# A mixture of experts adds its rows onto the tokens' sums by an indirect transfer instead of storing them and gathering two a token

## The chip, the core and the metric

The kernel runs on one core of a Trainium2 chip, as one program in one launch. The metric is the device time of an execution in microseconds. Three executions of the kernel before took 2960.57, 2951.2 and 2957.2 us, a median of 2957.2 us. The engines are PE (TensorE), DVE (VectorE), ACT (ScalarE), POOL (GpSimd) and SP (SyncE). ACT, POOL and SP also issue transfers.

## What is computed

One layer of a streaming encoder: modulated normalisation, two recurrent mixers side by side, an output projection, and then a mixture of experts, in float32. There are 2176 tokens (2048 of a prompt, 8 streams of 16) of width 1024. The change touches the mixture of experts alone:

```python
grp = argmax(g_logits); p_grp = softmax(g_logits)[grp]          # one of 4 groups
top_v, top_i = lax.top_k(e_logits of that group, 2)             # 2 of its 8 experts
gates = p_grp * softmax(top_v)
hdn = silu(xb @ wg[e]) * (xb @ wu[e])                           # wg, wu: 1024 x 512
yb  = (hdn @ wd[e]) * gate[:, None]                             # wd: 512 x 1024
y   = zeros.at[buf_tok].add(yb)                                 # each token: the sum of its two rows
x   = x + g2 * y ;  out = rmsnorm(x, final_norm_w)
```

## The kernel before

The program has four parts, one after the other, with a barrier of all engines between them: `project`, `recur`, `merge` and `experts`.

**Merge** goes over 17 tiles of 128 tokens. It projects the mixers' output, adds the residual (stored as `x1`), normalises (stored as `h2`) and routes each token: two experts and two gates. SyncE writes zeros over all of `y_rows`, three tiles of rows for each tile of tokens (`t["y_rows"]`, line 2081), and loads the weights of the first two experts.

**Planning** (the head of `experts`). Each assignment of a token to an expert gets a row: experts one after another, each rounded up to whole blocks of 32 rows, with at least two blocks for an expert. VectorE works out the row numbers, and two tables of ones and zeros, `is_block` and `is_place`, in four groups of eight or nine assignments (lines 2506 to 2515). PE multiplies them, group by group (line 2687), and so turns the lists round: for every block, which token is in each of its 32 places. `rows[:, g]` then holds for 128 partitions the row numbers of quarter rows in `h2`: partition 32q + i is quarter q (256 values) of the block's token i. There are 150 blocks in this run.

**The block loop** runs over blocks of 32 tokens, in pairs. Its steps for block g:
- POOL gathers the block's tokens, 128 rows of 256 values, from `h2` into `xg` (lines 2648 to 2651), two blocks ahead. Two buffers.
- DVE turns them (`turn_x`, line 2539) into `xT`.
- PE makes gate and up (`gate_up`, line 2699, 32 matmuls, 64 in the profile as each goes in two passes) and then `down` of the block before (line 2710).
- ACT makes the sigmoid (line 2598), DVE the product `hid` (lines 2551, 2553), and turns it (line 2556).
- DVE copies the block before out of PSUM (`keep_y`, line 2535) into `y0` or `y1`. It waits until the store from that buffer has landed.
- ACT stores it, four transfers of 32 rows of 1 KB (`store_y`, line 2589), into `y_rows`. This stands behind the sigmoid in ACT's own order.
- SP loads the next expert's weights as soon as the last block of an expert has been read: gate and up, 2 MB each, then down, 2 MB (`load_expert`, line 1989). During the first twelve pairs it also loads a tile of `x1` (line 2419), so 12 of 17 are kept.

Each engine runs its own list in order, and the waits between them are semaphores.

**The last stage** goes over the 17 tiles. POOL gathers for each token its two rows of `y_rows` (line 2660). ACT scales the first by its gate (`scale`, line 2610), DVE adds the second times its gate (line 2570) and multiplies by the modulation (line 2574). PE adds `x1` and the result in PSUM by means of an identity matrix (lines 2759, 2763). ACT takes the sum of squares and the root, DVE normalises (line 2564), SP stores the tile. The last five tiles of `x1` are loaded when the last block's matmuls are done (line 2430).

## Time and profile before

| what | value |
|---|---|
| three executions | 2951.2, 2957.2, 2960.57 us |
| the profiled execution, its own time | 2960.53 us |
| its span (first to last instruction) | 2958.6 us |
| PE / DVE / ACT / POOL busy over the span | 92 / 51 / 29 / 12% |
| granted TensorE clock, mean over the span | 0.968 |
| read from / written to device memory | 411.77 / 165.60 MB |

A row of the profile names a line of the kernel, an engine, an operation and the tiles written and read (`out<-in`, buffer numbers left out, so `moe_y` is `y0` or `y1` and `scratch_h` is `h2`). "Idle before" is the time that the engine stood still just ahead of it, and behind the arrow is what ended this. In a timeline row, `x4` means that four such operations are merged into one row. DMA share is the mean busy share of the 16 DMA engines. The queue q1 carries what SP issues, q10 what ACT issues, and q0 what POOL issues.

### The profile page before, as it was taken

The numbers are of one execution on the slowest core, as the hardware profiler recorded it, in microseconds if no ns is written. First come the engines' busy times: TensorE is split into PE (matmuls) and PEld (weight loads), VectorE is DVE, ScalarE is ACT, GpSimd is POOL, SyncE is SP. The second block draws the span as 40 slices with busy tenths as digits, with TensorE's granted clock in tenths as the row PEclk, the third lists the DMA queues.
The fourth block names the chain that finished last, engine by engine and source line by source line (L and its number), as shares of the span: only waits on it lengthen the run. The fifth ranks groups of instructions, "written<-read, shape, count | busy, mean of one in ns | idle before, by whom it ended". The sixth has DMA issues, their size and how long they took to land. (4 is left out here: it accounts for less than half of the span.)

```text
span 2958.6 us, 80057 instructions
## 1 busy us (share of the span) xinstructions
PE 2727.0 (92%) x33313; PEld 1714.7 (58%) x33314; DVE 1521.0 (51%) x3704; ACT 847.7 (29%) x1747; POOL 351.7 (12%) x477
## 2 busy tenths in 40 slices
PE   6998999999999989999999699976999999999988
PEld 2432445455454547887878455543666667666753
DVE  3246356556666656777777445454333333333328
ACT  2347334333444433444444222220000000000006
POOL 0000000000000000211213000001122222222223
PEclk9999999999999989999999799997999999999999
DMA  8641024223232286665563586571798668778768
GB/s 300 215 151 43 31 91 136 92 101 128 101 122 92 94 262 155 163 187 157 151 180 117 171 289 224 221 277 62 274 377 325 238 252 328 277 293 321 294 211 342
DMA packets 307723, 580.29 MB, mean 196 GB/s; under 512 B 56494, under 2 KB 240742, under 8 KB 292168
## 3 DMA queue, kind: packets, MB, share of 16 engines
q1 hardware_dynamic: 257544, 486.12, 46.4%
q0 software_dynamic: 18736, 70.27, 6.7%
q10 hardware_dynamic: 31248, 21.08, 2.4%
q8 instruction: 150, 2.46, 0.3%
q14 instruction: 45, 0.37, 0.0%
HBM read 411.77 MB, written 165.60 MB: 195 GB/s over the span
## 5 line engine op out<-in xcount | busy, mean ns | idle before, releaser
L523 PE MATMUL pj_P<-normed,pj_wc 128*128 128x448 f32 (+2 forms) x1600 | 594.9, 519 | 0.9 <-ACT pj_stage L656 0.9
L2699 PE MATMUL moe_PG<-wgu,moe_xT 128*32 128x256 f32 x9600 | 557.1, 381 | 37.0 <-DVE moe_hid L2553 18.3
L2699 PEld LDWEIGHTS moe_PG<-wgu,moe_xT 128*32 128x32 f32 x9600 | 381.4, 110 | 192.7 <-issue 61.7
L523 PEld LDWEIGHTS pj_P<-normed,pj_wc 128*128 128x128 f32 x1600 | 295.8, 190 | 259.6 <-issue 243.6
L2710 PE MATMUL moe_PTY<-wd,moe_hT 128*32 128x256 f32 x4800 | 295.2, 379 | 4.5 <-DVE moe_hT L2556 4.4
L2598 ACT ACTIVATE moe_sg<-moe_PG 128x128 f32<-128x128 f32 x150 | 41.6, 277 | 828.2 <-PE moe_PG L2699 648.7
L2539 DVE STREAM_TRANSPOSE moe_xT<-moe_xg 128x256 f32<-128x256 f32 x151 | 98.6, 653 | 321.8 <-PE moe_PG L2699 315.6
L2132 PE MATMUL merge_PO<-merge_w,merge_mT 128*128 128x512 f32 x544 | 239.7, 599 | 0.8 <-DMA merge_w<-in_w_out 0.5
L2710 PEld LDWEIGHTS moe_PTY<-wd,moe_hT 128*32 128x32 f32 x4800 | 193.3, 110 | 75.3 <-DVE moe_hT L2556 7.6
L2638 POOL DMA_INDIRECT moe_xg<-scratch_h,moe_row x152 | 148.2, 975 | 570.9 <-DVE moe_xT L2539 562.5
L2132 PEld LDWEIGHTS merge_PO<-merge_w,merge_mT 128*128 128x128 f32 x544 | 102.6, 191 | 125.2 <-issue 124.5
L2535 DVE COPY moe_y<-moe_PTY 128x256 f32<-128x256 f32 x151 | 64.0, 424 | 186.7 <-DMA scratch_y_rows<-moe_y 145.8
L444 PE MATMUL pj_P<-pj_wt,normed 128*128 128x512 f32 x272 | 120.4, 596 | 0.0
L282 POOL DMA_DIRECT2D pj_wc<-in_w_in x20 | 17.6, 883 | 676.7 <-PE pj_P L525 640.0
L554 PE MATMUL pj_P<-pj_wt,normed 128*128 128x512 f32 x208 | 92.7, 599 | 0.0
L1808 DVE COPY_PREDICATED re_Y<-re_const,re_P 128x256 f32<-128x256 uint32 x166 | 64.4, 441 | 52.4 <-PE re_P L1339 49.8
L908 DVE SCALAR_TENSOR_TENSOR pj_lf<-pj_P,pj_z 128x448 f32<-128x448 f32 (+1 forms) x20 | 12.2, 611 | 151.4 <-ACT pj_z L715 151.4
L677 ACT ACTIVATE pj_rk<-pj_P,pj_keep_mu 128x448 f32<-128x448 f32 (+1 forms) x60 | 35.5, 601 | 184.2 <-DVEq L950 91.6
L838 DVE SCALAR_TENSOR_TENSOR pj_hk<-normed,pj_prm,pj_hk 128x512 f32<-128x512 f32 x96 | 65.5, 745 | 39.7 <-ACT pj_hk L639 39.4
L2246 DVE TENSOR_TENSOR merge_x<-merge_PO,merge_maps 128x1024 f32<-128x1024 f32 x17 | 20.8, 1225 | 124.8 <-PE merge_PO L2132 124.8
L444 PEld LDWEIGHTS pj_P<-pj_wt,normed 128*128 128x128 f32 x272 | 50.7, 192 | 58.3 <-issue 58.3
L958 DVE TENSOR_TENSOR pj_hk<-pj_hk 128x224 f32<-128x224 f32 (+2 forms) x240 | 71.6, 375 | 2.9
(428 smaller groups left out, 4007.3 us busy)
## 6 DMA issues: line engine op xcount, KB each, us to landing
wgu<-in_w_gate SPq DMA_DIRECT2D x32, 2048.0 KB
wgu<-in_w_up SPq DMA_DIRECT2D x32, 2048.0 KB
wd<-in_w_down SPq DMA_DIRECT2D x32, 2048.0 KB
scratch_y_rows<-merge_zeros SPq DMA_DIRECT2D x51, 512.0 KB, 5.0
scratch_hk<-pj_hk SPq DMA_DIRECT2D x16, 1344.0 KB, 5.8
normed<-scratch_hk SPq DMA_DIRECT2D x32, 640.0 KB, 8.0
re_hkf<-scratch_hk SPq DMA_DIRECT2D x32, 640.0 KB
scratch_y_rows<-moe_y ACTq DMA_DIRECT2D x604, 32.0 KB
```

Source lines behind the costliest of these rows:

```text
L444: ins = eng.matmul(P[2 + m % 2][:, :], hT_cols(m)[:, k, :], wt[:, k, :], start=(k == 0), stop=(k == KD - 1))
L523: ins = eng.matmul(bank[:, 0:wp], wc[:, j, k, :], hT[:, k, k0:k0 + wp], start=(k == 0), stop=(k == KD - 1), skip_group_check=True)
L554: ins = eng.matmul(PQ[:, :], rows[:, k, :], wt[:, k, :], start=(k == 0), stop=(k == KD - 1))
L838: ins = eng.scalar_tensor_tensor(out, before, prm[:, p:p + 1], out, ALU.mult, ALU.add)
L958: step(eng.tensor_tensor(d, d, s, ALU.mult))
L1808: eng.copy_predicated(every_other(Y[lv - 1], g), level_mask(C_LEVEL_T, lv).bitcast(U32).unsqueeze(1).to_broadcast([128, 4, CH]), heads(src ...
L2132: ins = eng.matmul(PO[:, half, :], mT[:, n % 2, k, :], w[:, k, 512 * half:512 * half + 512], start=(k == 0), stop=(k == KD - 1))
L2535: eng.tensor_copy(y[p][:, :], PY[:, :]).then_inc(ev("y_kept"), 1)
L2539: eng.transpose(xT[:, :, :], xg[p][:, :].rearrange("p (i k) -> p k i", k=KD)).then_inc(ev("xT_made"), 1)
L2638: eng.indirect_dma_start(xg[p][:, :], None, t["h2"].rearrange("t (q c) -> (t q) c", q=4), bass.IndirectOffsetOnAxis(ap=row[:, p:p + 1], ax ...
L2699: ins = eng.matmul(PG[32 * q:32 * q + 32, 0, 0:256].rearrange("p (a b) -> p a b", a=2), xT[:, k, :], wgu[p][:, :, k, 128 * q:128 * q + 128 ...
L2710: ins = eng.matmul(PY[32 * n:32 * n + 32, :], hT[:, k, :], wd[p][:, k, 256 * n:256 * n + 256], start=(k == 0), stop=(k == KE - 1))
```

## The change

Blocks' rows are no longer stored in a buffer of their own. A tensor `acc` (one row a token, and 32 spare ones ahead) is zeroed in `merge`, and each block's rows are added onto it by an indirect transfer of GpSimd with `compute_op=ALU.add`. The gate is multiplied in ahead of that, in the product `hid`; the planning makes for this a second table `gate_rows` beside `rows`, by the same kind of matmuls. Empty places point at the spare rows. The last stage loads each tile of `acc` by a plain transfer. All 17 tiles of `x1` are loaded in the loop; their room overlaps the planning's tables.

```diff
@@ merge, SyncE: zeros
-                for part in range(3):
-                    eng.dma_start(t["y_rows"][ds(at_tile(i, n) * 3 + 128 * part, 128), :], zeros[:, :]).then_inc(ev("zeros_out"), 16)
+                    for name in ("h2", "acc"):
+                        eng.dma_start(t[name][0:BLOCK, :], zeros[0:BLOCK, :]).then_inc(ev("zeros_out"), 16)
+                eng.dma_start(t["acc"][ds(at_tile(i, n) + BLOCK, 128), :], zeros[:, :]).then_inc(ev("zeros_out"), 16)
@@ experts, SyncE
-                with eng.Fori(1, 1 + N_KEPT) as i:
+                with eng.Fori(1, N_EXPERTS // 2) as i:
                     load_pair(i)
                     eng.dma_start(x1[:, ds(i - 1, 1), :].rearrange("p a n -> p (a n)"), t["x1"][ds(i * 128 - 128, 128), :]).then_inc(ev("x1_in"), 16)
...
-                eng.wait_ge(ev("y_made"), total(eng) + 1)
-                for n in range(N_KEPT, NT):
-                    eng.dma_start(xs[n], t["x1"][128 * n:128 * n + 128, :]).then_inc(ev("rest_in"), 16)
+                eng.wait_ge(ev("scattered"), total(eng) * 16 + 32)
+                for n in range(NT):
+                    eng.dma_start(added[n], t["acc"][BLOCK + 128 * n:BLOCK + 128 * n + 128, :]).then_inc(ev(f"added_in{n}"), 16)
@@ experts, VectorE: planning
                     eng.sem_inc(ev("places_ready"), 1)
+                    step(eng.tensor_tensor(gate_place[:, a, :], gate_place[:, a, :],
+                                           gates[:, :, :].rearrange("p a b -> p (a b)")[:, a].unsqueeze(2).to_broadcast([128, n_a, BLOCK]), ALU.mult))
+                    eng.sem_inc(ev("gates_placed"), 1)
...
                 eng.sem_inc(ev("rows_ready"), 1)
+                eng.wait_ge(ev("gates_made"), 1)
+                step(eng.tensor_copy(of_gates[:, :], PH[:, 1, 0:MAX_BLOCKS + 1]))
+                eng.sem_inc(ev("gates_kept"), 1)
+                eng.wait_ge(ev("gates_spread"), 1)
+                step(eng.tensor_copy(gate_rows[:, :], PG[:, 1, 0:MAX_BLOCKS + 1]))
+                eng.sem_inc(ev("gate_rows_ready"), 1)
@@ experts, VectorE: block loop
                     eng.wait_ge(ev("y_made"), g)
-                    eng.wait_ge(ev(f"y{p}_out"), stored * 64 + 64)
+                    eng.wait_ge(ev("y_free"), g)
                     eng.tensor_copy(y[p][:, :], PY[:, :]).then_inc(ev("y_kept"), 1)
...
-                        eng.tensor_tensor(hid[:, :], sg[:, :], PG[:, 0, 128:256], ALU.mult).then_inc(ev("hid_ready"), 1)
+                        eng.wait_ge(ev("gate_row_ready"), g + 1)
+                        eng.scalar_tensor_tensor(hid[:, :], sg[:, :], gate_row[:, p:p + 1], PG[:, 0, 128:256], ALU.mult, ALU.mult).then_inc(ev("hid_ready"), 1)
@@ experts, VectorE: last stage
-                    eng.wait_ge(ev("scaled"), n + 1)
-                    eng.scalar_tensor_tensor(a, b, gates[:, n, 1:2], a, ALU.mult, ALU.add).then_inc(ev("rows_summed"), 1)
-                    eng.wait_ge(ev("rows_summed"), n + 1)
+                    eng.wait_ge(ev(f"added_in{n}"), 16)
@@ experts, ScalarE
-                    for n in range(4):
-                        eng.dma_start(t["y_rows"][ds(g * BLOCK, BLOCK), 256 * n:256 * n + 256], y[p][32 * n:32 * n + 32, :]).then_inc(ev(f"y{p}_out"), 16)
@@ experts, GpSimd
+                def scatter(p):
+                    eng.sem_inc(ev("scatter_begun"), 1)
+                    eng.indirect_dma_start(t["acc"].rearrange("t (q c) -> (t q) c", q=4), bass.IndirectOffsetOnAxis(ap=to_row[:, p:p + 1], axis=0), y[p][:, :], None,
+                                           compute_op=ALU.add).then_inc(ev("scattered"), 16)
...
                         eng.wait_ge(ev("xT_made"), i * 2 + (p + 1))
                         gather(p)
+                        eng.wait_ge(ev("hid_ready"), i * 2 + (p + 1))
+                        eng.tensor_copy(gate_row[:, p:p + 1], gate_rows[:, ds(i * 2 + p, 1)]).then_inc(ev("gate_row_ready"), 1)
+                        eng.wait_ge(ev("scattered"), i * 32 + (16 * p + 16))
+                        eng.sem_inc(ev("y_free"), 1)
+                        eng.tensor_copy(to_row[:, 1 - p:2 - p], rows[:, ds(i * 2 + p, 1)]).then_inc(ev("to_row_ready"), 1)
+                        eng.wait_ge(ev("to_row_ready"), i * 2 + (p + 2))
+                        eng.wait_ge(ev("y_kept"), i * 2 + (p + 2))
+                        scatter(1 - p)
@@ experts, TensorE: planning
+                def gates_of(g):
+                    eng.wait_ge(ev("gates_placed"), g + 1)
+                    for n in range(*PLACE_GROUPS[g]):
+                        q = n % 4
+                        ins = eng.matmul(PH[32 * q:32 * q + 32, 1, 0:MAX_BLOCKS + 1], gate_place[:, n, :], is_block[:, n, :], start=(n < 4), stop=(n >= NA - 4))
...
                 for g, (a0, a1) in enumerate(PLACE_GROUPS):
+                    if g > 1:
+                        gates_of(g - 2)
```

GpSimd, the loop over pairs of blocks (two blocks a turn), before:

```order
L2648 ISA
L2648 COPY moe_row<-moe_rows 128x1
L2649 REGISTER_ALU
L2650 REGISTER_ALU
L2638 DMA moe_xg<-scratch_h,moe_row 128x256
L2648 ISA
L2648 COPY moe_row<-moe_rows 128x1
L2649 REGISTER_ALU
L2638 DMA moe_xg<-scratch_h,moe_row 128x256
```

and after the change, for the first block of a turn (`moe_to_row` holds the row numbers of the block that is added, `moe_gate_row` its gates):

```order
L2660 COPY moe_row<-moe_rows 128x1
L2662 REGISTER_ALU
L2640 DMA moe_xg<-scratch_h,moe_row 128x256
L2665 ISA
L2665 COPY moe_gate_row<-moe_gate_rows 128x1
L2666 ISA
L2668 REGISTER_ALU
L2668 COPY moe_to_row<-moe_rows 128x1
L2669 REGISTER_ALU
L2645 DMA scratch_acc<-moe_y,moe_to_row 8832x256
```

A second copy with its wait, and a third with the scatter, now stand between one gather and the next.

TensorE, the planning's matmuls, from the counts of assignments to the first block, before:

```order
L2675 MATMUL moe_PG<-moe_member,table_const 128x512
L2676 MATMUL moe_PG<-moe_member,table_const 128x32
L2680 MATMUL moe_PTY<-moe_member,table_const 128x510
L2680 MATMUL moe_PTY<-moe_member,table_const 128x34
L2687 MATMUL moe_PH<-moe_is_block,moe_is_place 32x201 x34
L2690 MATMUL moe_PG<-moe_of_quarters,moe_quarters 128x201
```

and after, where the tables lie in one tile `moe_tiles`, line 2713 makes the row numbers and line 2703 the gates:

```order
L2713 MATMUL moe_PH<-moe_tiles 32x201 x17
L2703 MATMUL moe_PH<-moe_tiles 32x201 x9
L2713 MATMUL moe_PH<-moe_tiles 32x201 x9
L2703 MATMUL moe_PH<-moe_tiles 32x201 x8
L2713 MATMUL moe_PH<-moe_tiles 32x201 x8
L2716 MATMUL moe_PG<-moe_of_quarters,moe_quarters 128x201
L2703 MATMUL moe_PH<-moe_tiles 32x201 x17
L2720 MATMUL moe_PG<-moe_of_gates,moe_quarters 128x201
```

Seventeen matmuls of the gates now stand among the place groups, and seventeen and the last one behind the row numbers, ahead of the first block.

## Rows read from the trace of the kernel before

**Rows 1.** Windows of block loop, last stage, inside a weight burst: us, busy, clock, DMA, GB/s

```profile
2034.00:2872.00 838.00, 798.80 (x14400) 572.41 (x14400) 285.50 (x752) 41.59 (x150) 174.45 (x301) 1.00 0.73 282
2872.00:2958.60 86.60, 66.69 (x136) 25.95 (x136) 62.33 (x51) 46.58 (x86) 34.22 (x34) 0.86 0.87 339
2503.97:2520.67 16.70, 15.55 (x286) 10.94 (x276) 5.34 (x15) 0.83 (x3) 3.47 (x6) 1.00 1.01 424
```

**Rows 2.** Chain that ended last: start us, us, what; one block, last-stage tiles

```profile
2385.89 3.45 PE moe_PG L2699 x64
2389.34 1.73 PE moe_PTY L2710 x32
...
2901.80 1.98 PE moe_PTY L2763 x4
...
2949.72 1.95 PE moe_PG L2763 x4
```

**Rows 3.** Timeline, first gather: start, us, engine, line, operation [idle before <-releaser]

```profile
2031.21 1.07 POOL L2638 DMA_INDIRECT moe_xg<-scratch_h,moe_row  x1 [0.92 <-POOL moe_row L2641]
...
2034.09 0.64 DVE L2539 STREAM_TRANSPOSE moe_xT<-moe_xg 128x256 f32<-128x256 f32 x1 [4.11 <-DMA moe_xg<-scratch_h,moe_row]
...
2034.78 2.79 PE L2699 MATMUL moe_PG<-wgu,moe_xT 128*32 128x256 f32 x24 [5.26 <-DVE moe_xT L2539]
```

**Rows 4.** Timeline, last kept blocks and last stage

```profile
2867.02 0.42 DVE L2535 COPY moe_y<-moe_PTY 128x256 f32<-128x256 f32 x1 [0.51 <-PE moe_PTY L2710]
...
2869.97 0.42 DVE L2535 COPY moe_y<-moe_PTY 128x256 f32<-128x256 f32 x1 [2.23 <-PE moe_PTY L2710]
...
2877.22 1.28 ACT L2604 ACT_TABLE_LOAD   x1 [11.65 <-DMA scratch_y_rows<-moe_y]
...
2888.43 3.78 PE L2763 MATMUL moe_PTY<-wgu,table_const 128*128 128x512 f32 x4 [7.43 <-DVE wgu L2574]
...
2897.98 1.88 PE L2763 MATMUL moe_PH<-wgu,table_const 128*128 128x512 f32 x4
...
2899.70 1.88 PE L2759 MATMUL moe_PTY<-moe_x,table_const 128*128 128x512 f32 x4
```

**Rows 5.** Waits in the block loop: who waited for whom, us, times, longest

```profile
DVE moe_y L2535 <- DMA scratch_y_rows<-moe_y: 145.8, 63, 4.3
```

**Rows 6.** Timeline, two blocks inside a weight burst

```profile
2408.48 1.75 ACTq L2589 DMA_DIRECT2D scratch_y_rows<-moe_y  x4
...
2413.57 0.42 DVE L2535 COPY moe_y<-moe_PTY 128x256 f32<-128x256 f32 x1 [0.52 <-PE moe_PTY L2710]
...
2417.87 0.29 DVE L2553 TENSOR_TENSOR moe_hid<-moe_sg,moe_PG 128x128 f32<-128x128 f32 x1
...
2420.42 0.42 DVE L2535 COPY moe_y<-moe_PTY 128x256 f32<-128x256 f32 x1 [2.27 <-DMA scratch_y_rows<-moe_y]
```

**Rows 7.** DMA view of the block loop: queue: packets, MB, share of 16 engines

```profile
q1 hardware_dynamic: 15271, 196.77, 58.1%
q10 hardware_dynamic: 28800, 19.70, 7.8%
q0 software_dynamic: 7248, 19.80, 6.8%
```

**Rows 8.** Timeline, a gather issued as a weight burst begins

```profile
2384.22 0.66 DVE L2539 STREAM_TRANSPOSE moe_xT<-moe_xg 128x256 f32<-128x256 f32 x1 [2.70 <-PE moe_PG L2699]
...
2385.68 0.98 POOL L2638 DMA_INDIRECT moe_xg<-scratch_h,moe_row  x1 [3.92 <-DVE moe_xT L2539]
...
2392.98 0.18 POOL L2648 COPY moe_row<-moe_rows 128x1 int32 x1 [1.07 <-DMA moe_xg<-scratch_h,moe_row]
```

**Rows 9.** Timeline, last two place groups of the planning

```profile
2023.39 2.22 PE L2687 MATMUL moe_PH<-moe_is_block,moe_is_place 128*32 128x201 f32 x18 [1.61 <-DVEq L2515]
...
2026.29 1.57 PE L2687 MATMUL moe_PH<-moe_is_block,moe_is_place 128*32 128x201 f32 x16 [0.68 <-DVEq L2515]
```

**Rows 10.** DMA issues: KB each, median us to landing

```profile
merge_m_in<-scratch_mix SPq DMA_DIRECT2D x17, 512.0 KB, 4.7
```

126 lines of the change are left out of this document (63 added, 63 removed).

## The prediction

> **What bounds the kernel now.** I read the table of stretches first: the change touches the planning of the blocks (from 1994 to 2034 us), the block loop (838 us) and the last stage (87 us), and some zero stores before them. In the loop PE is busy 798.8 us at a granted clock of 1.00 [rows 1], so the block's work on PE is what counts. Of 150 blocks each takes 3.45 us of gate/up and 1.73 us of down matmuls back to back [rows 2], 5.18 us, so 777 us for all. The loop really lasts 835.6 us, from the first matmul at 2034.78 to the last kept block at 2870.39 [rows 3, 4]; 59 us are lost. The waits name the loss [rows 5]: VectorE sat 145.8 us, in 63 waits, before copying a block out of PSUM because the store of the block two earlier had not landed, and the ScalarE queue then issues four stores (1.75 us, [rows 6]) ahead of the next sigmoid.
>
> Why the stores are late is in the DMA view [rows 7]: weight loads (q1) take 58.1% of the 16 engines in this stretch, 487 us of full use, in 30 bursts (32 experts, two loaded ahead). A stretch inside a burst shows a DMA share of 1.01 [rows 1]. In a burst a block's stores last from 2408.48 to 2420.42, 11.9 us (two more read there: 11.9 and 11.6), so two buffers allow one block in some 5.85 us [rows 6]. A check of this reading: 487/5.85 = 83 blocks go out in bursts, the other 67 take 67 x 5.18 = 347 us, together 834 us against 835.6. I use the same sum for the changed kernel.
>
> **The block loop: what replaces the store.** The four stores of ScalarE go. In their place GpSimd issues one indirect transfer a block, which adds 128 rows of 1 KB onto the sums, and before it waits until the *previous* one has landed. So stores that overlapped two deep become a chain one deep. A link of this chain is: issue to landing, the small copy of the row numbers (0.19 us), and the gap from such a copy to the start of an indirect issue (0.92 us, [rows 3]); 1.1 us beside the landing.
>
> The trace has no scatter and no accumulate. The nearest row is the gather, with the same 128 x 1 KB and the same queue. With idle DMA engines it takes 2.9 us from the start of its issue to its reader (2031.21 to 2034.09, [rows 3]); in a burst 7.3 us (2385.68 to 2392.98, the copy that waited for it, [rows 8]; three others there gave 7.1 to 7.3). A far bound above is the 11.9 us of the present stores, which are 192 packets a block where the gather is 48 (28800 packets for 150 blocks, 7248 for 151, [rows 7]). The bound below is the 2.9 us of the idle gather, for a scatter that a burst doesn't slow. I take the gather in a burst less 0.5 us: load adds 4.3 us to it, and of the two hardware queues it shares the engines with, the stores' one (7.8% of the time against 58.1%, 12% of both) is gone. That gives 6.7 + 1.1 = 7.8 us a link in bursts.
>
> A rule bears on the two ends. "DMA: Bandwidth & Descriptors" of the Trainium skill (section "Anatomy of one DMA — SWDGE (gpsimd) path") prices a GpSimd transfer at 2.0 us plus bytes over 436 GB/s, which would be about 2.3 us here, an estimate from that page; by it the chain is off the path and the first rival below holds. The idle gather agrees (2.9 us), the gather in a burst doesn't (7.3 us). The same section says that most of a small transfer is the receipt of the write and that HBM is the slowest target, so that a scatter should land later than a gather; no row here shows it.
>
> Can the chain be late without hurting PE? Follow GpSimd after a kept block: 0.8 us to the issue (as from VectorE's transpose end at 2384.88 to 2385.68, [rows 8]), 0.98 us scatter, 0.19 us row copy, 0.9 us, 0.98 us gather, 0.19 us copy of the block's gate column, which the hidden product now needs: 4.1 us. The row of the trace that this must meet comes 3.9 us after a kept block (2413.99 to 2417.87, [rows 6]), and it has some 0.3 us to spare. So there is no cushion: a scatter issued late makes the next gate column, the next hidden product and PE equally late. With idle engines the chain's link is 2.9 + 1.1 = 4.0 us and the other loop through GpSimd is 2 x 5.16 us for two blocks (3.3 us from a scatter's start to the hidden product, 0.6 to the next gate/up, 3.45, 2.2 to the kept block, 0.8), just under 5.18. I take 5.18 there.
>
> The sum: 487/7.8 = 62 blocks in bursts, 88 x 5.18 = 454 us outside, 941 us; +105 us. With the gather's full 7.3 us it is 487/8.4 = 58, 92 x 5.18 = 477, 964; +128.
>
> What the change gives in this loop: sigmoids no longer wait behind store issues and VectorE no longer for two-deep stores; both are inside the 59 us that the sum has already replaced. Three more loads of x1 (512 KB each) and two before the maps move under the loop; at the burst's 424 GB/s [rows 1] each is 1.2 us of DMA, 4 to 6 us of burst or, by the sum, 2 us; I leave it in the range.
>
> **Planning, +3.5 us.** VectorE multiplies gates into the place tables: 0.46, 0.42, 0.46 us stand ahead of the fourth group (with gaps 1.5 us), 0.42 us behind it, and five small steps of 0.1 to 0.2 us that fall into PE's time. PE gets 34 more matmuls. A group lasts 2.22 or 1.57 us [rows 9]. The gates of groups 0 and 1 go ahead of the place groups 2 and 3 and push the last place group from 2027.86 [rows 9] to about 2029.9 (+2.0). Those of groups 2 and 3 (3.8 us) come after the row numbers, then a copy (0.4), a matmul (1.0) and a copy (0.4), all of which VectorE awaits before it turns the first block; the first gather and its reader took 3.9 us from the row numbers' copy, this takes some 5.4 to 6, so +1.5. At the least it is 1.5 us (only VectorE's), at most all the added PE and VectorE work, 10 us.
>
> **Last stage, -11 us.** Now: the last block is kept at 2870.39, its stores land at 2877.2, two gathers a tile begin, ScalarE and VectorE scale and sum, and the first gated sum reaches PE at 2888.43 [rows 4]. After: the scatter before last starts 0.8 us after 2867.44 (the end of that copy, [rows 4]), lands 2.9 later, +1.1 to the last one's start at 2872.3, landing 2875.2 (no burst runs here); SyncE's load 0.3 + 4.7 us (median of a 512 KB load from scratch, [rows 10]) and the gate multiply 1.23 us bring PE to 2881.5: -7 us. If a scatter costs 11.9 us here too it is +11 instead. Then 17 tiles: from tile 3 to 16 there are 13 steps in 47.92 us [rows 2], 3.69 each, where PE waits for VectorE. One of VectorE's three operations a tile goes, and ScalarE's scaling too; PE's own pace is 2 x 1.72 us (2897.98 to 2899.70, [rows 4]), 3.44: 16 x 0.25 = -4 us. The loads run at 1.2 us a tile and are not late. The end after the last sum is the same.
>
> **Merge, 0.** 34 of 51 zero stores go (and two small ones come). They go through SyncE beside matmuls of 14 us a tile; no compute row waits for them, and the merge's end is VectorE's routing chain. If this cover were gone, it would be a gain of the 2.9 us that SyncE waits for the last zeros.
>
> Sum in the profiled execution: 2960.5 (span 2958.6, and 1.9 around) + 105 + 3.5 - 11 + 0 = 3058. The median of the runs, 2957.2, is 3.3 lower: **3055 us**.
>
> **Rivals.**
> (a) *Faster: the chain is off the path.* A scatter lands within 4 us even in a burst. For it: 48 packets instead of 192, no read side in HBM other than its sum rows. Against it: every gather in a burst. Its price: the gather is now issued behind the scatter, 2.05 us after the scatter's start and 5.1 us after gate/up ended, lands 7.2 us later, and the block's turn, hidden product and gate/up (4.9 us) follow; three blocks in 17.2 us, 5.75 each: 487/5.75 = 85, 65 x 5.18 = 337, 824 us, -12. Total 2941 in the profile, 2938 as median. If the gathers get quick as well the loop is 777 us, 2891. 22%.
> (b) *Row by row.* The accumulate makes a packet of each row, and a scatter costs as much as the present stores, 11.9 us: a link of 13.0, 487/13 = 37, 113 x 5.18 = 585, 1072, +236: 3186. For it: the present stores of 1 KB rows are single packets; against it: the gather's rows of 1 KB go four to a packet (19.80 MB in 7248). 18%.
> (c) *Slightly slow.* A link of 6.2 to 7.0 us in bursts (less competition than now): 487/6.6 = 74, 76 x 5.18 = 394, 881: +45, 2995. 12%.
> (d) *No change*: a link of 6.0 us, 487/6.0 = 81, 69 x 5.18 = 357, 838, +3; with the ends' -7.5, 2953. 6%.
> (e) *Slower between bursts too.* Issuing the scatter costs GpSimd twice the gather's 0.98 us; half of the difference per block, 0.45 x 88 = +40 us on top of the forecast or of (b). It lies in the range.
> The forecast itself, a link of 7.0 to 9 us: 42%, alone 3010 to 3110.
>
> **The numbers.** Within 0.3%, 9 us, nothing can be told from no change. Faster 0.22 (a), same 0.06 (d), slower 0.72. The range leaves out the far half of (b) and of (a): 2930 to 3180.
>
> **What will show it.** Right: VectorE's wait for the store becomes waits of the hidden product for the gate column (POOL); GpSimd idle before its row copy for the scatter, some two a burst; scatter starts 7 to 9 us apart in bursts and 5.2 outside; the loop near 940 us at clock 1.00. The first gated matmul of the last stage some 11 us after the last kept block, then 3.44 us a tile. Wrong: scatters that land in a burst under 5 us (a), or over 10 (b); a loop of 5.3 us a block outside bursts (e); a granted clock that falls in the loop because PE now stands still for 3 us a block.

## The result and the profile after

The changed kernel took 3237.7 us (median of 4 runs, 3233.3 to 3244.9), the kernel before 2958.7 us (4 runs): a ratio of 1.0948, 95% interval 1.0932 to 1.0963. Forecast were 3055 us and a range of 2930 to 3180. The sign was right, and 279 us are lost where 98 were forecast. The profiled execution has a span of 3234.0 us against 2958.6.

The table of stretches of the changed kernel, to set beside [rows 1]: the block loop, and two short stretches in and behind a weight burst in which PE had just started again after a pause. Columns: stretch and length, busy time of each engine with its count of instructions, granted clock, DMA share, GB/s.

```profile
2029.00:3155.00 1126.00, 876.01 (x14401) 597.60 (x14402) 279.63 (x752) 42.86 (x151) 479.08 (x752) 0.91 0.64 212
2503.10:2506.40 3.30, 3.14 (x32) 1.75 (x36) 0.66 (x3) 0.00 (x0) 0.00 (x0) 0.50 1.00 381
2513.40:2516.60 3.20, 2.68 (x28) 1.53 (x32) 1.00 (x3) 0.00 (x0) 1.55 (x3) 0.50 0.15 42
```

The whole loss is in the loop. Counted as before, from the first gate/up matmul (2029.31) to the end of the last kept block (3154.43), it lasts 1125.1 us against 835.6: +289.5, where the sum had +105. PE is busy 77 us longer in it than in [rows 1], and the rest is time that it stands still. The granted clock is 0.91 in it, and it was 1.00. The rest of the span, against before: from the start of the experts' part to the first gate/up matmul +2.0, last stage -8.6, and the experts' part starts 7.5 us earlier; 289.5 + 2.0 - 8.6 - 7.5 = 275.4, against 3234.0 - 2958.6 = 275.4.

The DMA queues in the loop of the changed kernel (2029 to 3155 us: packets, MB, share of 16 engines), to set beside [rows 7]. GpSimd's queue q0 has 28874 packets where it had 7248, for twice the bytes, and q10 has none:

```profile
q1 hardware_dynamic: 15952, 199.24, 44.1%
q0 software_dynamic: 28874, 39.50, 19.5%
```

The waits in the loop of the changed kernel (engine and tile, what it waited for, us in all, times, longest):

```profile
DVE moe_xT L2563 <- DMA moe_xg<-scratch_h,moe_row: 363.2, 57, 8.4
...
POOL moe_to_row L2668 <- DMA scratch_acc<-moe_y,moe_to_row: 271.4, 64, 9.0
PE moe_PG L2729 <- DVE moe_hid L2578: 246.9, 105, 7.0
...
DVE moe_hid L2578 <- POOL moe_gate_row L2665: 68.7, 34, 2.4
```

VectorE's 145.8 us for stores [rows 5] are gone. In their place it waits 363 us for *gathers*, which were late twice before (6.2 us in all), and GpSimd waits 271 us for scatters. The chain of waits shows how one burst costs this. From the changed kernel, in order of time (start, us, what):

```profile
2495.43 0.44 DVE moe_y L2559
...
2496.70 11.43 DMA scratch_acc<-moe_y,moe_to_row
...
2508.36 0.19 POOL moe_to_row L2668
...
2512.11 1.01 POOL moe_xg L2640
2513.12 0.21 POOL moe_gate_row L2665
...
2513.43 0.36 DVE moe_hid L2578
...
2513.92 5.01 PE moe_PG L2729 x64
...
2520.66 3.69 PE moe_PG L2729 x64
```

A scatter issued in a burst lands 11.7 us after its start (2496.70 to 2508.36). GpSimd stands at it, and behind it in its list are the scatter's own successor, the row copy, the next gather and the gate column, which lets the hidden product start at 2513.43. From the kept block (2495.43) to that product 18.0 us pass, and in them PE makes gate/up of two blocks (from 2495.31 and from 2503.26) and stands still twice: 2.6 us before the second, and 3.7 us from its down matmuls to 2513.92. The 64 matmuls that follow the longer pause take 5.01 us, the next 64 take 3.69: behind either pause the granted clock stood at 0.50, its lower level of 1.2 GHz (table above). ScalarE's sigmoids, one a block, are a good measure of the rhythm: in this burst they come 9.5 and 10.7 us apart, in most others 5.2, 6.0, 5.8, 7.2 and 13.5.

Three rows tell the gather's part (timeline, changed kernel; start, us, engine, line, in brackets the idle time before it and what ended it):

```profile
2499.35 1.01 POOL L2640 DMA_INDIRECT moe_xg<-scratch_h,moe_row  x1 [0.86 <-POOL moe_row L2660]
...
2501.93 0.63 DVE L2563 STREAM_TRANSPOSE moe_xT<-moe_xg 128x256 f32<-128x256 f32 x1 [5.74 <-DMA moe_xg<-scratch_h,moe_row]
...
2510.46 0.64 DVE L2563 STREAM_TRANSPOSE moe_xT<-moe_xg 128x256 f32<-128x256 f32 x1 [6.70 <-DMA moe_xg<-scratch_h,moe_row]
```

The gather was issued 2.65 us after the scatter, in the same queue, and its rows were there 11.1 us later; before it was 7.3 us in a burst [rows 8]. It landed behind the scatter; the packets of this queue are read below. The row at 2501.93 is the gather of the block before, issued at 2493.50 behind another scatter and 8.4 us on its way: this one made PE's shorter pause. The longer pause was ended by the gate column at 2513.33, 2.9 us after the late gather. So either of the two can be the last to come.

### The profile page after: what moved, and what is told of

Its sections match the earlier page's. It is cut to its first block and busy times, and to the rows that moved or that the text cites. A ratio compares the mean times of both kernels' runs of the same rounds, so it can differ in the third digit from the quotient of the medians.

```text
span 3234.0 us, 79323 instructions
## 1 busy us (share of the span) xinstructions
PE 2792.9 (86%) x33383; PEld 1738.6 (54%) x33384; DVE 1496.3 (46%) x3696; ACT 828.9 (26%) x1730; POOL 624.8 (19%) x897
## 3 DMA queue, kind: packets, MB, share of 16 engines
q0 software_dynamic: 35728, 72.37, 9.8%
q10 hardware_dynamic: 2256, 1.25, 0.1%
## 5 line engine op out<-in xcount | busy, mean ns | idle before, releaser
L2729 PE MATMUL moe_PG<-wgu,moe_xT 128*32 128x256 f32 x9600 | 621.8, 414 | 250.6 <-DVE moe_hid L2578 246.9
L2729 PEld LDWEIGHTS moe_PG<-wgu,moe_xT 128*32 128x32 f32 x9600 | 405.8, 119 | 459.7 <-issue 272.9
L2645 POOL DMA_INDIRECT scratch_acc<-moe_y,moe_to_row x152 | 241.4, 1588 | 226.8 <-DVE moe_y L2559 171.6
L2660 POOL COPY moe_row<-moe_rows 128x1 int32 x150 | 112.9, 753 | 0.0
L2578 DVE SCALAR_TENSOR_TENSOR moe_hid<-moe_sg,moe_gate_row,moe_PG 128x128 f32<-128x128 f32 x150 | 52.1, 347 | 111.0 <-POOL moe_gate_row L2665 68.7
L1696 POOL TENSOR_TENSOR re_yc<-re_yc,re_rst 128x512 f32<-128x512 f32 x15 | 15.6, 1042 | 412.0 <-ACT re_rst L1613 412.0
L2668 POOL COPY moe_to_row<-moe_rows 128x1 int32 x150 | 27.4, 183 | 283.7 <-DMA scratch_acc<-moe_y,moe_to_row 271.4
```

Source lines behind the costliest of these rows:

```text
L2578: eng.scalar_tensor_tensor(hid[:, :], sg[:, :], gate_row[:, p:p + 1], PG[:, 0, 128:256], ALU.mult, ALU.mult).then_inc(ev("hid_ready"), 1)
L2645: eng.indirect_dma_start(t["acc"].rearrange("t (q c) -> (t q) c", q=4), bass.IndirectOffsetOnAxis(ap=to_row[:, p:p + 1], axis=0), y[p][:, ...
L2660: eng.tensor_copy(row[:, p:p + 1], rows[:, ds(i * 2 + (p + 3), 1)]).then_inc(ev("row_ready"), 1)
L2729: ins = eng.matmul(PG[32 * q:32 * q + 32, 0, 0:256].rearrange("p (a b) -> p a b", a=2), xT[:, k, :], wgu[p][:, :, k, 128 * q:128 * q + 128 ...
```

## The experiments

The ratios are to runs of the kernel before that were made alongside (medians of 2951 to 2957 us). "Loop" is always the time from the first gate/up matmul to the end of the last kept block, in the kernel's own profile. Many of these kernels leave something out of the output; the expectation of each says what. The changed kernel, the two with the gather first and one array of sums, the one with its store to the same places, the one with 17 zero stores and the packed store compute everything.

| kernel | us | ratio (95%) | loop |
|---|---|---|---|
| before | 2951 to 2959 | 1 | 835.6 |
| changed | 3237.7 | 1.095 (1.093 to 1.096) | 1125.1 |
| plain write | 3120.2 | 1.057 (1.055 to 1.059) | 1001.7 |
| 32 rows of 1 KB | 3141.2 | 1.064 (1.062 to 1.066) | 1024.5 |
| 128 rows of 256 bytes | 3219.2 | 1.090 (1.088 to 1.092) | 1106.2 |
| weights in 2 KB pieces | 3182.9 | 1.076 (1.072 to 1.079) | 1060.1 |
| no scatter | 2925.2 | 0.989 (0.987 to 0.992) | 812.9 |
| no bursts | 2976.1 | 1.007 (1.005 to 1.009) | 862.5 |
| two arrays of sums | 3163.5 | 1.070 (1.068 to 1.073) | 1052.0 |
| gather first | 3186.3 | 1.077 (1.074 to 1.080) | 1070.9 |
| gather first, gates ahead | 3154.5 | 1.069 (1.066 to 1.071) | 1028.7 |
| gather first, two arrays | 3001.4 | 1.014 (1.013 to 1.016) | 895.2 |
| the same, plain write | 2908.1 | 0.984 (0.982 to 0.987) | 797.7 |
| before, no bursts | 2912.6 | 0.985 (0.984 to 0.987) | 792.4 |
| before, one store, contiguous | 2908.5 | 0.984 (0.982 to 0.985) | 793.2 |
| before, one store, same places | 3157.4 | 1.070 (1.067 to 1.072) | 1033.2 |
| before, 17 zero stores | 2956.2 | 1.000 (0.999 to 1.001) | 836.0 |
| before, packed store | 2914.2 | 0.987 (0.985 to 0.989) | 795.3 |

### Packets, bytes or the addition

Three kernels change the scatter alone.

```diff
 # plain write
-y[p][:, :], None, compute_op=ALU.add).then_inc(ev("scattered"), 16)
+y[p][:, :], None).then_inc(ev("scattered"), 16)
 # 32 rows
-...ap=to_row[:, p:p + 1], axis=0), y[p][:, :], None, compute_op=ALU.add)
+...ap=to_row[0:32, p:p + 1], axis=0), y[p][0:32, :], None, compute_op=ALU.add)
 # 128 rows of 256 bytes
-eng.indirect_dma_start(t["acc"].rearrange("t (q c) -> (t q) c", q=4), ..., y[p][:, :], ...
+eng.indirect_dma_start(t["acc"].rearrange("t (q c) -> (t q) c", q=16), ..., y[p][:, 0:64], ...
```

> The changed kernel with the scatter as a plain write: rows overwrite the sums instead of being added, all waits as they are. Theory P (packets: the add makes every row its own packet, 144 a scatter, and in a burst each packet waits its turn behind a weight packet): packets of q0 fall from 192 a block to about 96 (48 gather, 48 scatter), the scatter in a burst lands in 7 us instead of 11.6, the loop falls from 1125 us to about 950, time about 3060. Theory A (the addition itself, a read and a write in HBM, is what is slow): packets stay at 192 a block, the landing falls all the same, under 8 us, time about 3080. Theory O (the one-deep wait) alone: nothing changes if the packets and the landing stay, 3230.

> The changed kernel with a scatter of 32 rows of 1 KB instead of 128 (three quarters of each block are left out of the sums). Theory P: 32 + 16 packets, as a gather has, so 96 a block in q0; landing in a burst near 5 us after 11.6, gathers behind it 7 to 8 us instead of 11; the loop 870 to 930 us, time 2980 to 3040. Theory G (GpSimd's own list and issue set the pace, not the landing): the loop stays over 1050.

> The changed kernel with a scatter of 128 rows of 256 bytes instead of 1 KB (three quarters of each block's columns are left out, and the rows go to other places). The same bytes as the kernel with 32 rows, the same packets as the changed kernel. Theory P (count of packets): 144 packets a scatter, landing in a burst 10 to 11.6 us, the loop within 5% of 1125 us, time over 3180. Theory Y (bytes): as with 32 rows, 2980 to 3040.

GpSimd's queue in the three pages: the plain write, the 32 rows, the 128 narrow rows.

```profile
q0 software_dynamic: 21136, 72.37, 6.8%
```

```profile
q0 software_dynamic: 21136, 57.43, 6.5%
```

```profile
q0 software_dynamic: 35728, 57.43, 7.4%
```

152 scatters with the addition make 35728 - 21136 = 14592 packets more than as plain writes, 96 each. Since 32 rows with the addition give exactly the count of 128 rows written plainly, an adding scatter of 128 rows is 144 packets and a plain one 48: like the gather, four rows of 1 KB to a packet, while with the addition each row is its own. How long each takes in a burst, from the timelines of GpSimd of the 32 rows and of the narrow rows (the copy that waits for the landing stands under the scatter):

```profile
2235.14 1.38 POOL L2645 DMA_INDIRECT scratch_acc<-moe_y,moe_to_row  x1 [2.07 <-DVE moe_y L2559]
...
2242.39 0.18 POOL L2668 COPY moe_to_row<-moe_rows 128x1 int32 x1 [3.53 <-DMA scratch_acc<-moe_y,moe_to_row]
```

```profile
2222.62 1.59 POOL L2645 DMA_INDIRECT scratch_acc<-moe_y,moe_to_row  x1 [1.50 <-DVE moe_y L2559]
...
2233.79 0.18 POOL L2668 COPY moe_to_row<-moe_rows 128x1 int32 x1 [7.25 <-DMA scratch_acc<-moe_y,moe_to_row]
```

7.3 us with 48 packets, 11.2 with 144, and the same bytes in both. The median over all awaited landings is 7.2 us for the plain write (63 of them) and for the 32 rows (63), and of the 64 in the changed kernel the long ones are at 11.6 (30 of them take over 10.5, one a burst, and 32 take under 6). So it is the packets: with a quarter of the bytes and all the packets the loop loses 19 us of its 1125, with a third of the packets 101 to 123. The addition itself costs little: 32 adding rows land as 128 plain ones do, and further below a store of 144 packets without an addition lands in 10.3. Theory P held on the packets and fell short on the time: plain writes were to give a loop of 950 and the 32 rows at most 930, with a landing near 5 us; they gave 1002 and 1024, and 7.2.

### Does a small packet wait its turn behind a weight packet

```diff
-src = t[...][0, ds(e, 1)].rearrange("e (p k) n -> p (e k) n", p=128)
+src = t[...][0, ds(e, 1)].rearrange("e (k p) n -> p (e k) n", p=128)
```

> The changed kernel with the experts' weights loaded in pieces of 2 KB instead of some 13 KB (same bytes; the rows of each matrix land in another order, so the experts' result is another). Theory T (in a burst each small packet of GpSimd's queue waits for one weight packet of 0.65 us at its DMA engine): with packets of 2 KB that turn is short, a scatter in a burst lands in under 6 us, the loop falls below 1000 us. Theory S (the scatter shares the engines' bandwidth or the memory, and the weights' packet size is nothing to it): landing stays over 10 us, loop 1100 to 1150, time about 3230.

The scatters' landing in a burst fell from 11.6 to a median of 7.7 us and that of late gathers from 10.0 to 6.5, with the same 144 and 48 packets and nothing changed but the size of the weights' packets beside them: 2 KB for gate and up and 4 KB for down, where they had been 16 KB (the 13 KB of the expectation is the queue's mean). This is theory T, not quite to its number (6 us). "DMA: Bandwidth & Descriptors" of the Trainium skill says in its section "Queues, rings and completion order" that each DMA engine goes round its queues and empties a whole packet of one before it turns to the next. By that rule a scatter of 144 packets has 9 on each of 16 engines, and each waits for one weight packet; the runs agree in that both fewer small packets (11.6 to 7.2 us) and smaller neighbours (11.6 to 7.7 us) shorten the landing.

The trace of the changed kernel shows the turns themselves. These are the packets of all queues between 2501.45 and 2507.05 us, inside the scatter of the chain above, and (last line) between 2507.10 and 2509.60, behind it:

```profile
DMA packets 284, 2.23 MB, mean 398 GB/s; under 512 B 29, under 2 KB 156, under 8 KB 156
...
q1 hardware_dynamic: 144, 2.10, 89.4%
q0 software_dynamic: 140, 0.13, 14.6%
```

```profile
DMA packets 117, 1.18 MB, mean 472 GB/s; under 512 B 20, under 2 KB 21, under 8 KB 53
```

In the first 5.6 us there are 127 packets of 1 KB (156 - 29), the scatter's rows, and 128 of over 8 KB (284 - 156), which carry the 2.10 MB of weights, 16 KB each. That is one for one, eight of either on each engine, a turn of 0.70 us. None has the gather's 4 KB, though that gather was issued at 2499.35; its 32 packets (53 - 21) come in the second stretch. So the queue served the gather behind the scatter. It is alike in all 30 bursts: the scatter's rows take 5.3 to 6.8 us, and the gather's packets begin where they end. The turns also give the difference between the two kinds of scatter: 96 packets more are 6 on an engine, 6 x 0.70 = 4.2 us, and 11.6 - 7.2 = 4.4 were measured. They do not give all of what a burst adds to 48 packets: three turns are 2.1 us, and the landing went from 2.9 to 7.2. The rest lies ahead of the transfer's first packet, which came 1.8 us after the start of the idle gather of [rows 3] and 4.2 us after that of the gather in a burst of [rows 8]; why is open.

The loop itself gained only 65 us, not the 125 that T expected. Two things differ: here most awaited scatters (61 of 73) take over 6 us, while in the changed kernel half of them landed in 4 to 6; and the smaller weight packets took more of the engines' time (the weights' queue 53.0% of 1030 us, 546 us, against 44.1% of 1126 us, 497 us).

### Bursts, and what GpSimd costs without them

```diff
 # no bursts: every load of a weight matrix in the loop
-eng.dma_start(gate_up[:, n, :, :] if n < 2 else down[:, :, :], src)
+eng.dma_start(gate_up[0:1, n, 0:1, :] if n < 2 else down[0:1, 0:1, :], src[0:1, 0:1, :])
 # no scatter
-                        scatter(1 - p)
+                        eng.sem_inc(ev("passed"), 1)
```

> The changed kernel without weight bursts in the loop: each load of a weight matrix from the second pair of experts on moves 2 KB instead of 2 MB (those experts compute with stale weights). Theory G+: without bursts a block takes 5.5 to 5.7 us, as between bursts now, since GpSimd's list (1.6 us of scatter issue, two row copies, a gather, a gate copy) is longer than PE's 5.18; loop 830 to 860 us, time about 2950. Theory B (all the loss lies in the bursts): 5.18 us a block, loop 777 us, time 2880.

> The changed kernel without the scatters of the block loop (the first and the last stay); GpSimd still copies rows and gates and waits for every kept block, and the sums lack nearly all blocks. Loops so far: 1125 us with the scatter, 1002 as a plain write of 48 packets. Theory Q (the transfer in GpSimd's queue is what costs: its own landing and the gather behind it): gathers in a burst fall to the 7.2 us of before, blocks between bursts to 5.2 us, loop 780 to 850 us, time about 2930. Theory G (GpSimd's list of copies and waits costs even without the transfer): blocks between bursts stay at 5.5 us or more and the loop above 900 us.

Without bursts a block takes 5.70 us (theory G+, though the time of 2976 us is above its 2950), 862.5 us in all, with the clock at 1.00: so some 85 us of the loop over PE's 777 have nothing to do with bursts, and the other 262 come with them. GpSimd's list of one block in that run (timeline; start, us, in brackets the idle time before):

```profile
2402.76 1.59 POOL L2652 DMA_INDIRECT scratch_acc<-moe_y,moe_to_row  x1 [1.42 <-DVE moe_y L2566]
2403.80 0.75 POOL L2667 COPY moe_row<-moe_rows 128x1 int32 x1
...
2406.42 0.20 POOL L2672 COPY moe_gate_row<-moe_gate_rows 128x1 f32 x1
2406.72 0.35 DVE L2585 SCALAR_TENSOR_TENSOR moe_hid<-moe_sg,moe_gate_row,moe_PG 128x128 f32<-128x128 f32 x1 [0.53 <-issue]
```

The forecast counted 0.98 us for the scatter's issue and 0.19 for the copy after it; here it is 1.04 until the copy starts and 0.75 for the copy, while the issue, drawn as 1.59 us, is still going on. These 0.6 us stand between the kept block and the gate column. The plain write of 128 rows took 0.99 us and its copy 0.20, and the blocks between bursts were then 5.2 to 5.4 us.

Without scatters the loop is 812.9 us, 22.7 *less* than before, though every copy and gather of GpSimd is still there, and its wait for the kept block (theory Q). The list as such costs little beside the transfer in it. It is not free: the gather still stands behind the kept block, and VectorE waited 101.3 us for 30 late ones; the run with the gather first and plain writes, below, has a loop 15 us shorter with all its transfers.

### One deep, or behind one another

```diff
 # gather first, in GpSimd's list of a block: the gather of block g+3 after the gate copy of g
-gather(p); copy gate_row[p]; wait scattered; copy to_row; scatter(1 - p)
+copy gate_row[p]; gather(3 - p); wait scattered; copy to_row; scatter(1 - p)
 # two arrays of sums
-eng.wait_ge(ev("scattered"), i * 32 + (16 * p + 16))
+eng.wait_ge(ev(f"scattered{1 - p}"), i * 16 + 16)
 # gates ahead, on top of gather first
-eng.tensor_copy(gate_row[:, p:p + 1], gate_rows[:, ds(i * 2 + p, 1)])
+eng.tensor_copy(gate_row[:, 1 - p:2 - p], gate_rows[:, ds(i * 2 + (p + 1), 1)])
```

(The lines of the first are shortened to their order. With two arrays `scatter(p)` also adds into array p, and the last stage reads the first alone.)

> The changed kernel with two arrays of sums, one for even and one for odd blocks, so that a scatter waits only for the one two before it (the last stage reads the first array alone; odd blocks are left out of the output). Theory O (the chain one deep is what costs): scatters overlap, the loop falls by some 200 us, to near the 836 us of before. Theory P (the queue's packets are served at a fixed pace in a burst, 192 a block whatever the waits): two scatters and a gather share the same queue, a pair takes nearly as long as two apart; the loop falls by under 80 us, to 1050 or more, time about 3170.

> The changed kernel with GpSimd's list in another order: the gather of a block is issued ahead of the scatter that would stand before it, and the gate copy ahead of both; everything is computed. Theory Q1 (much of the loss is the gather behind the scatter, late by its issue and in its queue): the gather's waits on VectorE halve, blocks between bursts take 5.2 us instead of 5.7, the loop falls to 1000 us or less, time 3110 or less. Theory O' (the serial scatter of 11.6 us sets a burst's pace, whatever stands before): loop 1080 or more, time about 3190.

> The gather ahead of the scatter and two arrays of sums together (the last stage reads the first array alone, so odd blocks are left out of the output). Alone they left a loop of 1071 and 1052 us of 1125. Theory H (GpSimd, held by the landing of one scatter, is late with the next block's gate column and gather; each edit alone leaves one of the two waits standing): together they take away most, every block but the burst's worst takes 5.2 us and that one under 9; loop 830 to 900 us, time about 2970. Theory P (the queue's 192 packets a block need their time in a burst, whoever waits): a burst still costs over 7 us more than its blocks' 5.2 each; loop over 990, time over 3090.

> The gather ahead and two arrays, and the scatter as a plain write of 48 packets (rows overwrite; odd blocks are left out too). With the adds of 144 packets the loop was 895 us, time 3001. Theory P (what is left of the loss is the 144 packets): loop 790 to 830 us, time 2910 to 2940. If it stays above 860, neither packets nor the two waits but GpSimd's issue is the rest.

> The gather ahead of the scatter as in the run before, and the gate column of a block copied one block earlier, so that GpSimd can wait for a scatter's landing without holding the next hidden product; one array of sums, everything computed. With the gather ahead alone, one block of each burst took 14.2 us (the landing of 11.6, then row copy, scatter issue and gate copy) and every other 5.2; loop 1071 us. Theory H (the hidden product waits only for the gate column): the 14 us block splits into one of 7 to 9 and the next near 6; loop 880 to 960 us, time 3000 to 3080. Theory C (the chain of scatters, one landing after the other, sets the burst): the block still takes over 11 us, as the kept block waits for its buffer; loop over 1020.

Each alone takes away one wait and leaves another. With two arrays the wait for scatters is nearly gone, and that for gathers stays (waits of that run, as above):

```profile
DVE moe_xT L2565 <- DMA moe_xg<-scratch_h,moe_row: 361.5, 57, 8.4
...
POOL moe_to_row L2673 <- DMA scratch_acc<-moe_y,moe_to_row: 23.5, 28, 1.9
```

With the gather first it is the other way round: no gather is late, but GpSimd still stands at the serial scatter, and now the gate column is what comes late:

```profile
POOL moe_to_row L2672 <- DMA scratch_acc<-moe_y,moe_to_row: 267.4, 59, 8.2
DVE moe_hid L2578 <- POOL moe_gate_row L2664: 212.6, 42, 8.0
```

One burst of that run, GpSimd and the hidden product (timeline):

```profile
2067.15 1.58 POOL L2645 DMA_INDIRECT scratch_acc<-moe_y,moe_to_row  x1 [0.88 <-issue]
...
2079.18 0.18 POOL L2672 COPY moe_to_row<-moe_rows 128x1 int32 x1 [7.86 <-DMA scratch_acc<-moe_y,moe_to_row]
...
2081.26 0.75 POOL L2664 COPY moe_gate_row<-moe_gate_rows 128x1 f32 x1
...
2082.11 0.35 DVE L2578 SCALAR_TENSOR_TENSOR moe_hid<-moe_sg,moe_gate_row,moe_PG 128x128 f32<-128x128 f32 x1 [7.37 <-POOL moe_gate_row L2664]
```

Blocks between bursts take 5.2 us here, so the 0.6 us of above are off the path too; one block of each burst takes about 14 (landing, copies, issue, gate copy). Taking the gate column out of this as well moves the wait on to the buffer of the kept block (VectorE waits 249 us for it, in 62 waits) and gives 42 us; gathers are late again too (189 us, in 61 waits). That is theory C in part: with one array the chain of landings holds the loop by one wait or another. How much of the rest is the late gathers, this run does not tell. Neither H (880 to 960) nor C (over 1020, but the block still over 11 us; it is mostly 9 to 10) was met in full.

Together, the gather first and two arrays give 895.2 us: -54 and -73 alone, -230 together. That is what a pair of waits looks like of which either suffices to hold the loop (theory H: 830 to 900). Of the single edits, two arrays had met theory P (1050 or more, as the queue's packets need their time) by its number but not by its reason: the same packets fit into 895 us here. The gather first met neither of its theories (at most 1000, at least 1080). With the packets gone too the loop is 797.7, 38 us less than the kernel before and 21 over PE's 777. Nothing is left of the loss; in that run VectorE waits for no gather, only 8.5 us (7 waits) for a buffer, otherwise for PE's blocks, and the clock is 1.00 (its table of stretches, and of its waits the one ahead of the kept block):

```profile
2030.00:2830.00 800.00, 787.39 (x14424) 648.31 (x14416) 291.31 (x753) 42.98 (x151) 381.34 (x759) 1.00 0.75 299
```

```profile
DVE moe_y L2561 <- PE moe_PTY L2752: 81.5, 143, 0.8
```

### The stores of the kernel before, from which the forecast was calibrated

```diff
 # one store, contiguous (the last stage reads by the old layout, so it takes other pieces)
-for n in range(4):
-    eng.dma_start(t["y_rows"][ds(g * BLOCK, BLOCK), 256 * n:256 * n + 256], y[p][32 * n:32 * n + 32, :])
+eng.dma_start(t["y_rows"].rearrange("t (q c) -> (t q) c", q=4)[ds(g * 128, 128), :], y[p][:, :])
 # one store, same places
+eng.dma_start(t["y_rows"][ds(g * BLOCK, BLOCK), :].rearrange("r (q c) -> q r c", q=4), y[p][:, :])
```

> The kernel before without weight bursts in the loop (each load moves 2 KB, from the second pair of experts on; those compute with stale weights). If PE alone bounds a block between bursts: 5.18 us a block, loop 777 us, 59 us less than before, time about 2898. If something else of the loop costs too: 2910 or more.

> The kernel before with one store of 128 rows of 1 KB a block, to one contiguous place of 128 KB, instead of four stores of 32 rows (the last stage still reads by the old layout, so the output takes wrong pieces). Theory P (packets): the packets of the stores' queue fall from 192 a block to about 48, they land in a burst in 7 us instead of 11.9, VectorE's 145.8 us of waits for them nearly vanish, the loop falls from 836 us to 780 to 800, time about 2910. Rival: each row of SBUF stays a packet of its own, 128 + 16: landing 9 us or more, loop above 810.

> The kernel before with its four stores a block as one of 128 rows of 1 KB, to the same places as before, so everything is computed as before. With one store to a contiguous place the loop was 793 us of 836 at 144 packets, landing 10.3 us of 11.9 in a burst, time 2908.5. Theory I (issue and packet count matter, not where the rows land): loop 790 to 797 us, 2905 to 2913. Rival (rows spread over lines of 4 KB land slower than contiguous ones): landing 11 to 12 us, loop 810 to 830, 2930 to 2950.

The ScalarE queue in the pages of the two, contiguous and same places:

```profile
q10 hardware_dynamic: 24000, 21.05, 2.1%
```

```profile
q10 hardware_dynamic: 22188, 21.04, 2.1%
```

The 2256 packets that the changed kernel has in this queue are not block stores. Before has 31248 in its page, so 28992 for 151 blocks, 192 each; one contiguous store makes (24000 - 2256)/151 = 144 (128 rows and 16 small ones), and lands in a burst in 10.3 us instead of 11.9. (The 11.9 count from the first of four issues; from the last of them the median is 10.4, so what the single store saved is about the time of the issues.) The loop is 793.2 us, theory P's time by another way: not 48 packets but 144, one issue of 0.34 us instead of 1.75, and that was enough for the 5.18 us rhythm. Even without bursts the kernel before took 792.4 us, not 777: about 15 of its 59 lost us are not the bursts' work.

To the same places as before it makes (22188 - 2256)/151 = 132 packets, 128 rows and 4 small ones, and is far slower (timeline of a burst):

```profile
2415.04 0.56 ACTq L2588 DMA_DIRECT2D scratch_y_rows<-moe_y  x1
...
2434.41 0.42 DVE L2535 COPY moe_y<-moe_PTY 128x256 f32<-128x256 f32 x1 [9.52 <-DMA scratch_y_rows<-moe_y]
```

The copy that reuses a buffer waits for the store two before it, and gets it after 19.4 us; the median of 32 such waits is 18.6. Four small packets where the others have 16 point to four engines instead of 16: the outermost of the store's three dimensions is 4. The packets between 2421.30 and 2429.10 us, inside that store, show it:

```profile
q1 hardware_dynamic: 210, 3.18, 95.3%
...
q10 hardware_dynamic: 52, 0.05, 1.9%
```

The 3.18 MB of weights are 194 packets of 16 KB, 12 on each of 16 engines. At a packet a turn the store would have had 192 on 16 engines; it had 52, as four engines would. "DMA: Bandwidth & Descriptors" of the Trainium skill, section "Why a DMA increments its semaphore by 16 and not by 1", says that the number of engines is the largest up to 16 that divides the slowest dimension of both sides; this run agrees with 4. The expectation had thought of slower lines in memory (11 to 12 us) and not of this.

```diff
 # before, packed store: GpSimd writes the block, gather first, wait for the write two before
-store_y(g, 1 - p)                                        # ScalarE's four stores
+eng.indirect_dma_start(t["y_rows"].rearrange("t (q c) -> (t q) c", q=4), bass.IndirectOffsetOnAxis(ap=to_row[:, p:p + 1], axis=0), y[p][:, :], None).then_inc(ev(f"stored{p}"), 16)
```

> The kernel before with ScalarE's four stores a block replaced by one indirect write of GpSimd to the same rows (its own table of row numbers, no add, so 48 packets), the gather ahead of it and a wait only for the write two before; gates, planning and last stage as before, everything computed. Theory P (packets a block and waits of GpSimd are all there is to it): the loop is the 798 us of the run with plain writes or some us less, as no gate is copied: 785 to 800 us, time 2905 to 2915, 1.4 to 1.8% faster than before. Rival (in a real layout the writes cost like scattered rows, or GpSimd's list is late without a slack): loop over 820, time over 2935.

It computes everything and is faster than both the kernel before and the changed one: 0.987 (0.985 to 0.989) of before, 2914.2 us. In its loop (waits):

```profile
POOL moe_xg L2635 <- DVE moe_xT L2548: 275.0, 139, 2.6
DVE moe_y L2544 <- PE moe_PTY L2734: 89.7, 142, 0.7
```

VectorE keeps a block nearly as soon as PE has made it (it waited 10.0 us in 6 waits for a buffer), and it is now GpSimd that waits for VectorE. The kernel has one table of row numbers more than before. Its edit changes three things at once (48 packets, the issue moved off ScalarE, the gather first), and the gain is not split between them.

### The merge

```diff
-for part in range(3):
-    eng.dma_start(t["y_rows"][ds(at_tile(i, n) * 3 + 128 * part, 128), :], zeros[:, :])
+eng.dma_start(t["y_rows"][ds(at_tile(i, n) + 256 * NT, 128), :], zeros[:, :])
```

> The kernel before with 17 zero stores of 512 KB in the merge instead of 51, over the rows that no block fills; everything is computed. Theory M (the stores hold SyncE's queue and the engines beside the merge's loads): the merge ends 5 to 8 us earlier, as it did in the changed kernel, time about 2950. Rival (the changed kernel's earlier end came from something else): within 2 us of before.

No difference: a ratio of 0.9999 (0.9988 to 1.0009). The first instruction of the experts' part stands at 1994.46 in the profile of before, at 1986.99 in that of the changed kernel and at 1986.69 here. But it stands as early in the kernel with one contiguous store, whose merge has all 51 zero stores:

```profile
1987.19 0.10 POOL L2628 MEMSET moe_eps<- 128x1 f32 x1 [360.81 <-POOLq L88]
```

So the 7.5 us in the comparison of the two profiles belong to the one execution of before, and are no effect of the change.

## Why the prediction was right or wrong

**The link of a scatter: the step that failed.** The forecast priced the landing at 6.7 us from the gather in a burst [rows 8], "128 x 1 KB and the same queue". The size was taken from the wrong row: the adding scatter has 144 packets and the gather 48, and the row nearest in packets is that of the present stores, 192 packets and 11.9 us [rows 6], which the text had as its far bound. In bursts the scatter landed at 11.6 us for the 6.7 of the sum, 30 times, once a burst. This was rival (b), given 18%, and the argument against it, that the gather's rows go four to a packet, holds for gathers and plain writes, not for the addition. For a plain write the same reasoning would have been good: 7.2 us measured.

**Between bursts, 5.18 us: failed, by 0.5.** It was 5.70. The reason is rival (e)'s: the scatter's issue holds GpSimd longer (1.59 us, and the copy behind it 0.75 for 0.19). The text had seen that there is no cushion and that a late scatter makes the gate column late, and priced 40 us for it, "on top of the forecast or of (b)". Both together are what happened. With the measured terms the sum's own form gives 487/12.7 = 38 blocks in bursts, and 112 x 5.70 = 638, 487 + 638 = 1125 us; the trace has 1125.1. The range had left out (b)'s far half, and with it this sum.

**How far that agreement goes.** Not far; that it meets to the microsecond is luck. The trace has 30 long scatters, not 38, and the same form gives 487/8.3 = 59 blocks and 91 x 5.2 = 473, 960 us for the plain write, and it took 1002. The check on the kernel before (834 against 835.6) was in part luck too: without bursts that kernel took 792.4 us and not 777, so 15 of the 59 us that the sum gave to bursts are not theirs. The form has no term for the gather, which in the queue behind a scatter lands in 11 us instead of 7.3. The forecast mentioned the gather's place behind the scatter only as a floor in rival (a) (5.75 us a block at 7.2 us), and took its landing as unchanged. In the changed kernel a long scatter is followed by a short one (11.6, then 4 to 6 us), so the link of 12.7 is too dear for half of the scatters; that the late gathers and the clock make up for it is an inference, no run splits the three. That either wait alone holds the loop is what the runs with one edit show (-54, -73, together -230).

**The clock: named as a sign, not priced.** It fell to 0.91 in the loop. Gate/up matmuls took 621.8 us of busy time where they took 557.1, 65 us more, almost all in 35 groups of 64, all of them behind a pause of over 1 us (up to 6.5 us each for 3.66). Where the pauses go, it comes back: 1.00 in the runs without bursts, in that with the gather first and two arrays, and in that with plain writes on top.

**Planning, +3.5: +2.0.** VectorE's part came as counted (0.46 and 0.42 us a multiply). The gate matmuls of the last two groups, after the row numbers, took 1.9 us and not 3.8.

**Last stage, -11: -8.6.** The first gated sum comes 11.6 us after the last kept block where it was 18.0 (-6.5 for -7). This is near by two errors that cancel: the scatters were slower (the one before the last took 4.0 us from start to reader for 2.9, the last starts 3.0 us after the last kept block for 1.9 and has landed 3.8 us later for 2.9), and the load of the first tile was quicker (3.5 us to its reader for 5.0). Then tiles are 3.43 us apart as forecast, but the rest gives -2.1 for -4: VectorE once waited 5.6 us for a store of the output, while of the tiles' loads behind the first only one was late, by 1.2 us. In the timeline of the changed kernel's last stage:

```profile
3157.43 1.56 POOL L2645 DMA_INDIRECT scratch_acc<-moe_y,moe_to_row  x1 [0.85 <-POOL moe_to_row L2675]
3161.27 9.69 SPq L2443 DMA_DIRECT2D wgu<-scratch_acc  x16
...
3164.72 2.46 DVE L2597 TENSOR_TENSOR wgu<-wgu,moe_tiles 128x1024 f32<-128x1024 f32 x2 [10.29 <-DMA wgu<-scratch_acc]
...
3166.00 3.78 PE L2791 MATMUL moe_PTY<-wgu,table_const 128*128 128x512 f32 x4 [9.53 <-DVE wgu L2597]
...
3187.62 1.28 DVE L2589 SCALAR_TENSOR_TENSOR wd<-moe_PTY,moe_mean,moe_tiles 128x1024 f32<-128x1024 f32 x1 [5.61 <-DMA out_y_prompt<-wd]
```

**Merge, 0: right.** Shown by the run with 17 zero stores.

**What is left open.** Why the adding transfer isn't packed is not shown, only that it is not; nor was it tried whether a scatter whose chain is one deep, as sums in one array need, can be made harmless in another way, such as sums of two blocks before one scatter. How the 230 us split between the two waits has no single answer, since they hide one another.

## What to carry to other kernels

Price a small transfer beside a heavy stream by its packets per DMA engine, not by its bytes or its kind: read the packet count of each queue in the page, divide by the transfers, and take the duration from the row nearest in count; here each packet on an engine cost one turn of 0.70 us beside 16 KB weight packets. Before moving a transfer into a queue, list what else is issued there and which engine waits in order behind it; a landing that is awaited in an in-order list is paid by everything below it. When one edit at a time gives little, try the pair before calling the cause a small one.
